# Token traffic in a second DMA queue, sample columns kept in SBUF, token loads moved into the expert stage, merged score loads

## The edit

Four things: ScalarE's program issues the loads of input rows and the stores of `y` in its own DMA queue, after it has squared `ht`. The sample tokens' columns stay in SBUF in a new tile `XS` and are copied into `XTr` by ScalarE, twice. Only one copy of block 0 is loaded ahead of the conveyor; its second copy and blocks 1 and 2 are loaded within it. The scores of each of the first four routings come in one load of 2048 columns instead of four of 512. The casts are also issued by pairs of groups, 128 of 512 KB where there were 64 of 1024 KB. `DIRECT` is empty, so all code that depends on it does nothing.

```diff
@@ -25,6 +25,10 @@
+PAIRS = NCH // 2
+DIRECT = ()
+SCRATCHED = [q for q in range(PAIRS) if q not in DIRECT]
+GROUPS = 4
...
@@ -125,6 +129,11 @@
+def token_stores(i):
+
+    return (i + 1) // 2 - (1 if i % 2 == SPOS % 2 and i >= SPOS else 0)
+
+
...
@@ -257,7 +283,7 @@
-        routing_tiles = [(f"Sb{i}", [128, 512], F32) for i in range(4)] + [
+        routing_tiles = [("Sall", [128, 2048], F32)] + [
...
@@ -280,7 +306,7 @@
-        t, o = place(nc, max(o, o_end), [("Vb0", [128, 2, 1024], BF16)])
+        t, o = place(nc, max(o, o_end), [("Vb0", [128, 2, 1024], BF16), ("XS", [128, 8, 16], BF16)])
...
@@ -338,6 +365,9 @@
+
+        def xn2T_of(i):
+            return XS[:, :, :] if kind_of(i) == SAMPLE else XTo[i % 2][:, :, :]
...
@@ -354,9 +384,9 @@
                 sp.dma_start(out=rt[sl][0:Pn, :], in_=rsrc).then_inc(s[f"in_ld{sl}"], 16)
 
             def store_xn2(i):
-                Pn, m = rows(i), sub_of(i)
                 sp.wait_ge(s["XT"], body_items(i))
-                sp.dma_start(out=XTs[m, :, :, 0:Pn], in_=XTo[i % 2][:, :, 0:Pn]).then_inc(s[f"XT_st{i % 2}"], 16)
+                if i != SPOS:
+                    sp.dma_start(out=XTs[sub_of(i)], in_=XTo[i % 2][:, :, :]).then_inc(s[f"XT_st{i % 2}"], 16)
 
             def store_scores(i, half):
                 Pn, m = rows(i), sub_of(i)
...
@@ -370,27 +400,52 @@
+            def load_all_scores(p):
+                m = ORDER[p]
+                if p >= 1:
+                    sp.wait_ge(s["S_used"], 4 * p)
+                sp.dma_start(out=Sall[0:sub_rows(m), :], in_=Ss[128 * m:128 * m + sub_rows(m), :]).then_inc(s["S_all"], 16)
+
             def load_xt(m):
                 sl = m % 4
-                if m >= 4 or m == 3:
+                if m >= 3:
                     sp.wait_ge(s["act_ps"], first_step(m - 1))
-                sp.dma_start(out=XTr[:, :, sl * 128:sl * 128 + 128], in_=XTs[m]).then_inc(s[f"XT_ld{sl}"], 16)
                 if sl < 2:
                     sp.dma_start(out=XTr[:, :, (sl + 4) * 128:(sl + 4) * 128 + 128], in_=XTs[m]).then_inc(s[f"XT_ld{sl}"], 16)
+                if m > 0:
+                    sp.dma_start(out=XTr[:, :, sl * 128:sl * 128 + 128], in_=XTs[m]).then_inc(s[f"XT_ld{sl}"], 16)
 
...
@@ -414,10 +469,6 @@
                 i = t - 3
                 if i <= LAST:
                     sp.wait_ge(s["h"], 2 * body_items(i))
-                    if i + NX <= LAST:
-                        load_item(i + NX)
-                    ydst = y_s if kind_of(i) == SAMPLE else y_p[128 * sub_of(i):128 * sub_of(i) + 128, :]
-                    sp.dma_start(out=ydst, in_=ht[i % 2][0:rows(i), :]).then_inc(s[f"y_st{i % 2}"], 16)
                 if t == 4:
                     sp.wait_ge(s["wc_ps"], 32)
                     sp.dma_start(out=KSj[:, :, :], in_=ck.rearrange("b j c -> j b c")).then_inc(s["kv_all"], 16)
...
@@ -432,17 +483,13 @@
                     sp.wait_ge(s["qks"], each(LAST))
                     sp.dma_start(out=nk_p, in_=kf[:, :]).then_inc(s["nkp_st"], 16)
                     sp.dma_start(out=nv_p, in_=vf[:, :]).then_inc(s["nkp_st"], 16)
-                    sp.wait_ge(s["XT_st0"], 16 * ((LAST - 2) // 2))
-                    sp.wait_ge(s["XT_st1"], 16 * ((LAST - 1) // 2))
+                    sp.wait_ge(s["XT_st1"], 16 * token_stores(LAST - 2))
                     load_u(0)
                     load_xt(0)
-                    sp.dma_start(out=XTr[:, :, 496:512], in_=XTs[SMP, :, :, 0:NS]).then_inc(s["XS_ld"], 16)
                     sp.wait_ge(s["ks_st"], 32)
                     load_v(0)
                     sp.wait_ge(s["S_used"], 16)
                     load_u(1)
-                    load_xt(1)
-                    load_xt(2)
                 if t == LAST + 3:
                     sp.wait_ge(s["nkp_st"], 32)
                     load_v(1)
...
@@ -460,34 +507,39 @@
                 if t in (SPOS + 1, 8, 10, 13):
                     sp.wait_ge(s["SA_st"], 16 * (t - 4))
                     sp.wait_ge(s["SB_st"], 16 * (t - 4))
-                    for u in range(4):
-                        load_scores({SPOS + 1: 0, 8: 1, 10: 2, 13: 3}[t], u)
+                    load_all_scores({SPOS + 1: 0, 8: 1, 10: 2, 13: 3}[t])
                 if i <= LAST:
                     store_scores(i, 0)
 
             for n in range(LAST_STEP):
                 w = window_of(n)
                 k = n - first_step(w)
-                if n >= 2 * NRP and n % 2 == 0:
-                    load_u(n // 2)
-                if n >= 2 * NRP and n % 2 == 1:
-                    load_v(n // 2)
+                q = n // 2
+                if n % 2 == 0:
+                    if NRP <= q and q not in DIRECT:
+                        load_u(q)
+                    if q - 2 in DIRECT:
+                        keep_u(q - 2)
+                else:
+                    if NRP <= q and q not in DIRECT:
+                        load_v(q)
+                    if q - 2 in DIRECT:
+                        keep_v(q - 2)
                 if k == 0 and w == 0:
                     sp.wait_ge(s["SA_st"], 16 * LAST)
                     sp.wait_ge(s["SB_st"], 16 * LAST)
-                    sp.wait_ge(s["XT_st0"], 16 * (LAST // 2))
-                    sp.wait_ge(s["XT_st1"], 16 * ((LAST + 1) // 2))
+                    sp.wait_ge(s["XT_st0"], 16 * token_stores(LAST - 1))
+                    sp.wait_ge(s["XT_st1"], 16 * token_stores(LAST))
                 if k in (0, 2) and w == 0:
                     load_scores(POS[3], k // 2)
                 if k in (9, 13) and w + 3 < NSUB:
                     load_scores(POS[w + 3], k // 4)
                 if k in (22, 24) and w + 4 < NSUB:
                     load_scores(POS[w + 4], (k - 22) // 2)
-                if k == 10 and 3 <= w + 1 < NSUB:
+                if k == 10 and w + 1 < NSUB:
                     load_xt(w + 1)
-                if k == 10 and w == NSUB - 1:
-                    sp.wait_ge(s["act_ps"], first_step(NSUB - 2))
-                    sp.dma_start(out=XTr[:, :, 512:528], in_=XTs[SMP, :, :, 0:NS]).then_inc(s["XS_ld"], 16)
+                if k == 18 and w == 0:
+                    sp.dma_start(out=XTr[:, :, 0:128], in_=XTs[0]).then_inc(s["XT_ld0"], 16)
                 if k == 14 and w == 1:
                     sp.wait_ge(s["ys_add"], 2)
                     sp.dma_start(out=y_s, in_=hb[0:NS, :]).then_inc(s["hb_st"], 16)
...
@@ -520,6 +572,23 @@
+            def convert(q):
+                g = q * GROUPS // PAIRS
+                pool.dma_start(out=UTs[q, :, 0:2048], in_=UT_d[q]).then_inc(s[f"UTs_cast{g}"], 16)
+                pool.dma_start(out=Vs[q, :, 0:2048], in_=V_d[q]).then_inc(s[f"Vs_cast{g}"], 16)
+
...
@@ -535,9 +604,8 @@
                     pool.wait_ge(s["xn"], each(i - 2))
                 if i == 2:
                     pool.wait_ge(s["kv_all"], 32)
-                for k in (2 * i - 2, 2 * i - 1):
-                    pool.dma_start(out=UTs[k * 2:(k + 1) * 2, :, 0:2048].rearrange("c p x -> p c x"), in_=UT_d[k * 2:(k + 1) * 2].rearrange("c p x -> p c x")).then_inc(s[f"UTs_cast{k // 8}"], 16)
-                    pool.dma_start(out=Vs[k * 2:(k + 1) * 2, :, 0:2048].rearrange("c p x -> p c x"), in_=V_d[k * 2:(k + 1) * 2].rearrange("c p x -> p c x")).then_inc(s[f"Vs_cast{k // 8}"], 16)
+                for q in SCRATCHED[(i - 1) * len(SCRATCHED) // NT:i * len(SCRATCHED) // NT]:
+                    convert(q)
                 if i == 3:
                     pool.wait_ge(s["setup_d"], 3)
                     pool.memset(etile[:, :], 2.718281828459045).then_inc(s["epool"], 1)
...
@@ -627,7 +703,7 @@
                     else:
                         pe.wait_ge(s["R_out"], 4 * (i - 1) + u - 1)
                     for dc in range(8):
-                        m = pe.matmul(O[u % 2][0:rows(i), :], lhsT=XTo[i % 2][:, dc, 0:rows(i)], rhs=Wc[:, dc, u * 512:(u + 1) * 512], start=(dc == 0), stop=(dc == 7))
+                        m = pe.matmul(O[u % 2][0:rows(i), :], lhsT=xn2T_of(i)[:, dc, :], rhs=Wc[:, dc, u * 512:(u + 1) * 512], start=(dc == 0), stop=(dc == 7))
                     m.then_inc(s["R_ps"], 1)
 
             def own_prev(i):
...
@@ -776,13 +852,15 @@
                 c0, c1 = token_columns(w)
                 base = ((w - 2) % 4) * 128
                 if n == first_step(w) and w < NSUB:
-                    pe.wait_ge(s[f"XT_ld{w % 4}"], (32 if w % 4 < 2 else 16) * (w // 4 + 1))
+                    pe.wait_ge(s[f"XT_ld{w % 4}"], 16 if w == 0 else (32 if w % 4 < 2 else 16) * (w // 4 + 1))
                 if n == 0:
-                    pe.wait_ge(s["XS_ld"], 16)
+                    pe.wait_ge(s["XS"], 1)
+                if n == first_step(2):
+                    pe.wait_ge(s["XT_ld0"], 32)
                 if n == first_step(NSUB):
-                    pe.wait_ge(s["XS_ld"], 32)
+                    pe.wait_ge(s["XS"], 2)
                 q = n // 2
-                pe.wait_ge(s[f"U_ld{q % NRP}"], 16 * (q // NRP + 1))
+                pe.wait_ge(*arrived(s, "U", q))
```

(101 more changed lines are left out.)

8 lines of the change are left out of this document (4 added, 4 removed).

## What the kernel has to compute

```python
xn = rms_norm(h_p, norm_mix_w)
q, k, v, u, gv = mixer_inputs(xn, pos, w_in, q_norm_w, k_norm_w, gm_v_norm_w)
attn = sink_attention(q, k_band, v_band, sinks, mask_p)
gm = spatial_gate(u, gv, w_spatial, b_spatial)
h_p = h_p + merge_heads(attn, gm, out_norm_w, w_out)
h_p = h_p + peer(rms_norm(h_p, norm_ffn_w), w_query, sub_keys, expert_u, expert_v)

def peer_tokens(xn, w_query, sub_keys, expert_u, expert_v):
    q = (xn @ w_query).reshape(n, PEER_HEADS, 2, HALF_KEY)
    s = jnp.einsum('nhpc,hpkc->nhpk', q, sub_keys)
    s_top, i_top = lax.top_k(s, TOPK)
    cand = (s_top[:, :, 0, :, None] + s_top[:, :, 1, None, :]).reshape(n, PEER_HEADS, TOPK * TOPK)
    best, idx = lax.top_k(cand, TOPK)
    ...
    g = jax.nn.softmax(best, axis=-1)
    act = gelu(jnp.einsum('nhkd,nd->nhk', expert_u[expert], xn))
    return jnp.einsum('nhk,nhkd->nd', (g * act), expert_v[expert])
```

## Where the time went without the edit

| what | value |
|---|---|
| time, median of 3 runs | 2897.14 us (2895.47 to 2898.46) |
| profiled execution, its own time | 2896.74 us |
| span of the profiled core (slowest of 8: 2878.5 to 2895.1) | 2895.1 us |
| PE busy | 2462.9 us, 85% |
| VectorE busy | 1600.3 us, 55% |
| ScalarE busy | 942.2 us, 33% |
| DMA, hardware queue q1 | 171152 packets, 488.42 MB, 53.1% of 16 engines |
| DMA, software queue q0 | 23440 packets, 77.60 MB, 22.7% of 16 engines |
| longest parts of the chain of waits | PE 68%, DMA 19% |

### Profiler output for the unedited kernel

One profiled execution on the slowest core, in us unless ns is written; L12 is line 12 of the kernel. 1 busy time (PEld: TensorE's weight loads), 2 busy tenths in 40 slices (PEclk: granted clock), 3 DMA queues, 4 the chain that ended last, 5 costly groups with the idle time before them and its releaser, 6 DMA issues.

```text
span 2895.1 us, 50442 instructions; the slowest of 8 cores (2878.5 to 2895.1 us)
## 1 busy us (share of the span) xinstructions
PE 2462.9 (85%) x15208; PEld 1327.6 (46%) x15208; DVE 1600.3 (55%) x4820; ACT 942.2 (33%) x1959; POOL 409.9 (14%) x103
## 2 busy tenths in 40 slices
PE   4773463736728999999999999999999999999998
PEld 1431131313314565555555555555555555555543
DVE  3663574657637876657566575675755744331111
ACT  3552342424513333223233232332323323221111
POOL 1020303122000222021120220202202020000000
PEclk8686686868869999999999999999999999999999
DMA  9899999999997876666666576565665665656678
GB/s 178 128 133 146 128 142 146 146 142 147 153 151 240 282 258 205 215 203 215 211 224 212 198 237 212 206 212 202 216 212 205 210 202 203 203 200 217 221 227 278
DMA packets 194848, 569.24 MB, mean 197 GB/s; under 512 B 48624, under 2 KB 53904, under 8 KB 194048
## 3 DMA queue, kind: packets, MB, share of 16 engines
q1 hardware_dynamic: 171152, 488.42, 53.1%
q0 software_dynamic: 23440, 77.60, 22.7%
HBM read 605.25 MB, written 107.48 MB: 246 GB/s over the span
## 4 chain that ended last, share of the span: by engine, by line
PE 68%; DMA 19%; another core or an unknown queue 3%; DVE 3%; SPq 2%; ACT 2%; issue 2%; DVEq 0%; POOL 0%; ACTq 0%; POOLq 0%
PE p_T L791 29%; DMA Ss<-s_Sst 11%; PE p_O L819 11%; PE p_M L819 9%; PE p_T L819 5%; PE p_F L819 5%; PE p_F L746 4%; DMA s_rt<-rtp 3%; DMA s_UTb<-UTs 2%; DMA s_win_b<-win 1%; PE p_F L563 1%; PE p_O L630 1%; DMA XTs<-s_XTo 1%; SPq L439 1%
## 5 line engine op out<-in xcount | busy, mean ns | idle before, releaser
L791 PE MATMUL p_T<-s_XTr,s_UTb 128*128 128x384 bf16 (+3 forms) x6144 | 1022.5, 310 | 13.9 <-DMA s_UTb<-UTs 11.2
L1058 ACT ACTIVATE s_HT<-p_T 128x384 bf16<-128x384 f32 (+3 forms) x768 | 351.5, 458 | 1406.9 <-PE p_T L791 1406.9
L791 PEld LDWEIGHTS p_T<-s_XTr,s_UTb 128*128 128x128 bf16 x6144 | 581.9, 98 | 439.7 <-issue 28.1
L1473 DVE TENSOR_TENSOR s_HT<-s_HT,s_WT 128x128 bf16<-128x128 bf16 (+2 forms) x1024 | 273.7, 288 | 708.6 <-ACT s_HT L1058 708.4
L521 POOL TENSOR_TENSOR s_Ge<-s_iotaf,s_Gd 128x128 f32<-128x128 f32 (+1 forms) x17 | 353.2, 20778 | 1495.1 <-DVE s_Gd L1388 1495.1
L819 PE MATMUL p_O<-s_Vb,s_HT 128*128 128x512 bf16 x1536 | 458.6, 380 | 3.0 <-DVE s_hb L1438 3.0
L819 PE MATMUL p_M<-s_Vb,s_HT 128*128 128x512 bf16 x1280 | 416.9, 379 | 2.8 <-DVE s_hb L1438 2.8
L986 ACT CAST s_WT<-p_F 128x512 bf16<-128x512 f32 x512 | 296.3, 582 | 15.8 <-PE p_F L746 15.5
L746 PE MATMUL p_F<-s_Ab,s_Bb 128*128 128x128 bf16 x2064 | 199.1, 220 | 57.8 <-ACT s_WT L986 51.0
L819 PE MATMUL p_F<-s_Vb,s_HT 128*128 128x512 bf16 x640 | 242.5, 379 | 2.5 <-DVE s_hb L1438 2.5
L819 PE MATMUL p_T<-s_Vb,s_HT 128*128 128x512 bf16 x640 | 242.6, 379 | 0.0
(11 more groups left out here) (184 smaller groups left out, 1998.2 us busy)
## 6 DMA issues: line engine op xcount, KB each, us to landing
s_UTb<-UTs SPq DMA_DIRECT2D x384, 512.0 KB, 4.9
s_Vb<-Vs SPq DMA_DIRECT2D x384, 512.0 KB, 3.8
UTs<-UT POOLq DMA_DIRECT2D x32, 1024.0 KB, 229.2
Vs<-Vv POOLq DMA_DIRECT2D x32, 1024.0 KB, 240.9
Ss<-s_Sst SPq DMA_DIRECT2D x32, 512.0 KB, 33.8
s_Sb<-Ss SPq DMA_DIRECT2D x64, 256.0 KB, 5.1
s_xt<-xp SPq DMA_DIRECT2D x17, 512.0 KB, 30.6
y_p<-s_ht SPq DMA_DIRECT2D x16, 512.0 KB, 42.1
```

The source lines that it names most:

```text
L791: mm = pe.matmul(A[:, c0:c1], lhsT=UTb[q % NRP][:, n % 2, dc * 128:(dc + 1) * 128], rhs=XTr[:, dc, base + c0:base + c1], start=(dc == 0), ...
L1058: act.activation(out=HT[n % 3][:, c0:c1], in_=A[:, c0:c1], func=AF.Gelu).then_inc(s["gelu"], 1)
L1473: last = v.tensor_tensor(out=hv, in0=hv, in1=WT[:, s0:s1, n % NCH, :], op=ALU.mult)
```

## On the chip

The edit hardly moved the run time (-0.37%).

The changed kernel took 2888.73 us (median of 7 runs; the kernel before, in the same comparison, 2898.46 us, 7 runs). The ratio is 0.9963, with a 95% interval of 0.9950 to 0.9977, which is about 10 us, 0.4%, faster; runs in which the cores of one die showed a lower granted clock and took some per cent longer (3 of the changed kernel's 7 and 1 of the other 7) are left out of it. The forecast was 2850 us, in a range of 2805 to 2890 us. The time lies inside the range, but the gain is a fifth of the 47 us that were forecast.

The account below looks back on a forecast made before the run. TensorE was taken to bound the kernel from about 1050 us, the DMA engines before it. Idle DMA time of 34 us, 10 us around it and a little for removed transfers made about 47 us: 2897 - 47 = 2850 us, range 2805 to 2890.

Parts of the forecast that it names:

- some 100 us so won: Front, before the conveyor: with score and input-row waits shorter and the SyncE gap gone, it might end 100 us sooner.
- 10 us around it: Just before and after the four idle stretches ahead of step 96: an estimated 10 us more to win.
- a little for transfers that go away: DMA work ahead of step 96: a small gain, given no separate figure, from transfers the change removes.
- The share of the casts: Front: a second queue for input rows and y gives the token path a larger DMA share beside the casts.
- The long issues at the front's end: Front's end: SyncE's issues of normalised-token loads, 19.37 and 22.69 us, together 42 us, hold the last score and y stores.
- the gap: Front's end: the 42 us SyncE's queue was held by two token-load issues; it should go.
- The failed step: Before conveyor step 96: only the DMA engines' idle share can be won, 34 us, as the casts' bytes stay.
- the 34 us: DMA idle time before step 96: 15.0 + 4.0 + 6.5 + 8.5 us in four stretches of 50 us.
- The other side: Slower outcome, about 2910 us, chance 0.08: casts lag, the conveyor waits at step 96, and DMA issues hold ScalarE.
- The forecast's slow case: Conveyor step 96: casts lag behind faster tokens and their last group is waited for; about 2910 us, slower 0.08.
- the three in each of 17 items: Front, in the slow case: ScalarE's own work held by its DMA issues, 3 in each of 17 items.

## Looking back

### Why the prediction was right in its direction and wrong in its size

In this part, the front is the pipeline over the 18 items, whose last output is the residual row `ht`; the conveyor is the 768 expert steps behind it; the casts are GpSimd's background DMAs that write the bf16 copies of the expert matrices. Times count from the start of the span on the slowest core.

The prediction said that TensorE bounds the kernel from about 1050 us on and the DMA engines ahead of it; that the front's waits shrink with a second queue; that the long issues at the front's end go away; and that of some 100 us so won, the part that stays is the idle share of the DMA engines before conveyor step 96, 34 us and 10 us around it. With a little for transfers that go away that gave 47 us. Measured were 10 us.

**The main cause.** Up to about step 20 the kernel is bound by the DMA engines, and the change leaves their work as it is. The front is faster by far more than the kernel: its last item was done at 655 us in place of 815 us, and the conveyor started at 768 us in place of 884 us. But the casts, which must all be written whatever the order, then ran until 890 us in place of 849 us and kept the DMA engines full. The conveyor's first 15 steps took 133 us in place of 31 us, TensorE waiting 72.1 us of them for weight loads, and step 20 came at 911 us in place of 924 us. From the start to step 20 the windows read so (us; busy us of PE, PEld, DVE, ACT, POOL; granted clock, DMA share, GB/s), first the kernel before, then the changed one:

```profile
0.00:924.00 924.00, 518.03 (x3052) 253.29 (x3053) 517.18 (x1392) 362.88 (x705) 139.90 (x90) 0.76 0.97 150
0.00:911.00 911.00, 514.75 (x3052) 250.76 (x3053) 517.83 (x1404) 364.86 (x706) 162.85 (x154) 0.77 1.01 153
```

924 us at 150 GB/s and 911 us at 153 GB/s are 139 MB both times: the same bytes, at engines that were already taken to 0.97 of their time. An early start of the conveyor only changes whose bytes go first. The shares of the DMA queues between 750 and 900 us show this (packets, MB, share; q0 is the casts', q1 SyncE's). Changed kernel:

```profile
q0 software_dynamic: 3281, 11.92, 64.6%
q1 hardware_dynamic: 4865, 9.27, 27.0%
```

Kernel before:

```profile
q0 software_dynamic: 2226, 8.55, 50.8%
q1 hardware_dynamic: 10671, 14.94, 37.7%
```

The casts do 3.4 MB more in this stretch, which they had done less in the front, and SyncE's queue moves 9.27 MB. After the casts the conveyor has 266 to 283 GB/s, which would be some 40 MB in 150 us. The test is by taking casts away: with the second half of them left out of both kernels, the change brought 59.5 us (2767.97 to 2708.46 us), the first 15 steps took 43 us, and TensorE waited 6.2 us for weight loads in them. The test doesn't part the casts' traffic from the long issues on SyncE's queue, as these are short without casts too. But the engines had little time left to give in the full changed kernel: their share was 1.00 from 800 to 850 us and 5 tenths or more in every 1.25 us from there to 889 us. And with the longest of these issues moved out of the way step 20 still came at 911 us.

**The share of the casts.** Right in kind. Between 300 and 450 us the casts' queue went from 83.1% (13.96 MB) to this, q10 being ScalarE's queue:

```profile
q0 software_dynamic: 3316, 12.07, 64.0%
q1 hardware_dynamic: 1940, 6.51, 24.6%
q10 hardware_dynamic: 1751, 4.49, 16.3%
```

But with input rows and y issued by SyncE again, and the rest of the change kept, the casts' queue already stood at 70.0% (12.75 MB) there, and the last item was done at 718 us. The Trainium skill says in "DMA: Bandwidth & Descriptors", section "Queues, rings and completion order", that each engine takes turns between the queue rows it has work for, a packet at a time; by that rule a third row takes from the casts' turns, and the trace agrees: without and with ScalarE's queue 70.0% and 64.0%. So the second queue accounts for about 63 us of the front's 160 us, and the other parts of the change for about 97 us. The prediction put the front's gain down to the queue and to the front's end; which of the other parts it was is not settled. The form of the casts is not it beside the second queue: put back to 64 casts of 1024 KB, they left the last item at 655 us.

**The long issues at the front's end.** The prediction wanted the gap gone that two issues of token loads, 19 and 23 us, made on SyncE. This step missed. Of the six loads of token columns ahead of the conveyor one is gone there (the sample columns), four moved into the conveyor (the prediction counted three), and one stayed. Behind the one that stayed, eight issues took SyncE 59 us between 641 and 702 us in the changed kernel, of which the longest are:

```profile
641.07 18.98 SPq L440 DMA_DIRECT2D s_Vb<-Vs  x1
683.15 13.35 SPq L440 DMA_DIRECT2D s_Vb<-Vs  x1
```

ScalarE then waited 65.6 us for a score store, and from the last `ht` to step 0 it took 113 us in place of 69 us: 44 us of the front's 160 us were lost there. In the conveyor, the issue of the load of block 1's columns, moved to step 10, took 29 us, and that of the V load behind it 33 us. With these loads moved on to step 32, step 15 came 22 us sooner and step 20 at the same time, 911 us, while the casts ended 16 us later; the kernel took 2882.77 us beside 2889.05 us, within the intervals.

**The failed step: "what can be won is the idle share of the DMA engines before that step".** That the DMA engines bound the work was right; the point up to which they do was not. In the changed kernel it is the end of the casts, 21 us ahead of step 20, and not step 96. In the kernel before, the engines were taken to 0.97 of the 924 us up to step 20, so that about 28 us could be won (an estimate, 0.03 of 924 us), and 13 us were; 10 us of them were left at step 96 and at the end. Of the 34 us, 19 us lay in the three stretches from 900 to 1050 us. There the conveyor is held by TensorE (in the changed kernel busy 44.6 to 47.4 of 50 us, and waiting 7.8 us in all for weight loads), and the DMA engines idle because nothing more is asked of them: they idle 20 us in the changed kernel. The other stretch, 850 to 900 us, had 15.0 us before and has 13.5 us after. The U load that TensorE waited for there was issued late, at 869.65 us, behind the two long issues. The chain of waits of the changed kernel has it so (start, us, what):

```profile
869.65 23.00 DMA s_UTb<-UTs
```

In 40 slices of that stretch's 50 us, the DMA share:

```profile
DMA  9999999999978867899989895879997211100000
```

From about 889 us the engines are at 1 or 2 tenths while TensorE still waits for its weights. The Trainium skill states in "DMA: Bandwidth & Descriptors", section "Why a DMA increments its semaphore by 16 and not by 1", that a transfer runs on up to 16 engines that finish independently. The trace agrees in that the load landed at 892.65 us, some 4 us after the mean share had fallen to 1 or 2 tenths; which engine was last isn't in it. From 894 us to the end of the stretch the share is under 1 tenth, because SyncE waited 15.6 us for the conveyor to give back a V buffer before it could issue the next load.

**The other side.** The forecast's slow case, casts that lag and hold the conveyor, was the mechanism that came, in part: as slow loads from step 0 on, not as a wait at step 96, and it took most of the gain and no more. ScalarE's own issues cost little: its three issues at 442 us took 0.33, 0.46 and 0.45 us. It had three in 13 items and one in the others, fewer than the three in each of 17 items that the forecast counted.

### What to carry to other kernels

Before a stage that overlaps a background transfer is made faster, ask what the next stage needs from the same DMA engines and when the background ends: here a larger share for the foreground moved it 41 us later, and the conveyor reached full pace only behind it. The idle share of an engine counts as a reserve only where work is waiting for it; here the 19 us behind the background's end belonged to TensorE. So add up the bytes to the point where both kernels meet, and their time at a full share: that bounds what a new order can win. And count the steps of the next stage in windows: a start 116 us sooner was worth 15 steps, which at full pace take 31 us.

### What the runs showed of the hardware

- Of two loads of 256 KB in pieces of 256 bytes, issued while the casts were in flight, the first took SyncE's sequencer 0.66 us, the second 29 us, and the next load 33 us. The same two issues behind the casts' end, at 927 us with the token loads at step 32, took 0.53 and 1.26 us, and with half of the casts left out, at 694 us, 0.57 and 2.43 us.
- With one DMA queue for the tokens beside the casts, the casts' queue had 70.0% of the engines' time between 300 and 450 us; with input rows and y in a second one, 64.0%. The moved bytes rose from 22.47 MB to 23.23 MB.
- Beside the second queue, casts of 512 KB and casts of 1024 KB, both in float32 rows of 8 KB, gave the same front to within a microsecond on the slowest core (last item at 655 us) and 12.07 and 12.08 MB between 300 and 450 us.
